# The start of an encoder trunk: second chunk of normed frames and a weight split moved ahead of reading out the first products, sums of squares moved from GpSimd to VectorE

## The chip, the cores and the metric

One Trainium2 chip, one program on 8 cores. Each core runs the same instructions on its own part of the frames, and the cores don't talk to each other. The metric is the device time of one launch in microseconds, that of the slowest core. A core has five engines with queues of their own: TensorE (matmuls, PE in the profile; PEld its weight loads), VectorE (DVE), ScalarE (ACT), GpSimd (POOL) and SyncE (SP, which here only issues DMAs). Each works its instructions off in order and waits on semaphores. 16 DMA engines move the data.

## What is computed

A trunk of two layers on 1024 prompt frames and 32 sample frames of width 1024, in fp32. The part that matters here is the very beginning: the modulation vector from `c`, the first norm, and the first products with the input projection of layer 0.

```python
def rmsnorm(x, g):
    y = x * lax.rsqrt(jnp.mean(x * x, axis=-1, keepdims=True) + EPS)
    return y * g

# layer 0
mod = jax.nn.silu(c) @ W['w_ada'][0] + W['b_ada'][0]
sh1, sc1, gt1, sh2, sc2, gt2 = jnp.split(mod, 6, axis=-1)
h = rmsnorm(x, g[0]) * (1 + sc1) + sh1
qa, ka, va, qkb, vb, ig, fg, og = jnp.split(h @ W['w_in_ab'][0], SPLIT_AB, axis=-1)
# ... attention over qa, ka, va; a matrix memory over qkb, vb, ig, fg, og; out projection
x = x + gt1 * rmsnorm(y, g[1])
x = x + gt2 * rmsnorm(swiglu(rmsnorm(x, g[2]) * (1 + sc2) + sh2, 0, W), g[3])
# layer 1 likewise, with another attention
```

## The kernel before

Frames lie as columns, the 1024 features as 8 blocks (k) of 128 partitions. Every product is made of three matmuls on rounded halves (fp32r): a tensor is split into a high half (a copy that rounds, made by ScalarE) and a low half (the rest, a subtraction on VectorE), and `hi*hi + lo*hi + hi*lo` is summed. This holds for the weights (`w_raw` -> `w_hi`, `w_lo`, lines 1515 and 2016) and for the normed frames (`h_hi` line 1562, `h_raw_in` line 2081, `h_lo` line 2021).

The weights come in tiles through a ring of 5 slots. SyncE issues their loads in the order of `TILES`, each as soon as the tile before it in the slot is used up. The tiles of the first products are 0 (`ka`), 1 (`va`), 2 to 5 (`qa`), 6 (`gates`), 7 to 10 (`vb`). `split_to(g)` splits all tiles up to g that aren't split yet, so a second call with the same g does nothing.

At the start of the core's queues SyncE issues the frames `x_late` (columns 512 to 1023), 8 pieces of modulation weights of 1 MB (`ada_first_w`), tiles 0 and 1, the frames `x_early`, then tiles 2 to 4. The first norm goes by chunks of 256 frames, in the order `N0_CHUNKS = (2, 3, 1, 0)`: squares on ScalarE (`n0_sq`, line 1544), a sum over 8 blocks by two adds (`n0_half`) and two matmuls with ones (`n0_sum`, line 932), the inverse root on ScalarE (`n0_root`, lines 1520 and 1522), the scaling of the frames on VectorE (`n0_norm`, line 2064), and then, in two halves of four k each, gain and shift with the split (`n0_h j q`, ScalarE line 1562, VectorE lines 2081 and 2021). Chunk 3 has eight ScalarE instructions a half and not four, as the sample frames in it have another modulation. The two adds are VectorE's for the first two chunks and GpSimd's (lines 759 and 761) for the last two.

A `unit` is one product of 256 to 512 columns: 24 matmuls on TensorE (lines 985 to 987) and a copy of the sums on ScalarE, its reading (`unit_read`, lines 1575 to 1581). Units go alternately into two PSUM banks, so unit u waits until unit u - 2 is read. Units 0 and 1 are `ka` and `va` on chunk 2, units 2 and 3 the same on chunk 3, 4 to 6 `qa` on columns 704 to 1023, 7 and 8 `ka` and `va` on chunk 1, 9 to 13 more of `qa`, 14 and 15 `gates`, which want all chunks. Within unit 2 the second four blocks wait for the second half of the chunk.

All five engines go through one list, `MIX0`, that `mixer0_schedule()` writes out, and each does its part of a step. So the order of this list is the order of instructions on every engine. A unit's splits follow a plan made ahead (`unit_plan`): unit 0 splits up to tile 0 before its sums are read and up to tile 1 after, unit 1 up to 2 and 3, unit 2 up to 4. GpSimd has its own code ahead of the list: its adds for the third chunk, four small loads (`cache_ak`, `cache_av`, `ka_keep`, `live`), its adds for the last chunk, a wait for all eight low halves (`n0_lo`), and then the loads of the attention's tables (`alibi` and two more, 1.8 MB) and of the next modulation weights (2 MB).

Of the kernel before, what the change touches and what calls it, by code (L numbers as in the profile page):

```python
# [8 lines left out]
ALU = mybir.AluOpType  # L9
# [148 lines left out]
def mixer0_schedule():  # L158

    order = []  # L160
    units = iter(range(UNIT["gates", 0, 0], len(UNITS)))

    ada = iter([("ada", g, k) if k < KD else ("ada_turn", g) for g in range(1, ADA_GROUPS) for k in range(KD + 1)])

    def unit(n=1):
        for _ in range(n):
            u = next(units, None)
            if u is not None:
                order.append(("unit", u))

    def ada_step(n=1):
        for _ in range(n):
            a = next(ada, None)
            if a is not None:
                order.append(a)
                if a[0] == "ada" and a[2] == KD - 1:
                    order.append(("ada_copy", a[1]))


    for j in range(2):  # L180
        order += [(n, j) for n in ("n0_sq", "n0_half", "n0_sum", "n0_root", "n0_norm")]
    order += [("ada_first",), ("n0_h", 0, 0), ("n0_h", 0, 1), ("unit", 0), ("n0_h", 1, 0), ("unit", 1), ("n0_h", 1, 1)]
    order += [("n0_sq", 2), ("n0_half", 2), ("unit", 2), ("unit", 3), ("n0_sum", 2), ("n0_root", 2), ("n0_norm", 2)]
    order += [("n0_sq", 3), ("n0_half", 3), ("unit", 4), ("n0_h", 2, 0), ("unit", 5), ("n0_h", 2, 1), ("n0_sum", 3), ("n0_root", 3)]
    order += [("unit", 6), ("n0_norm", 3), ("unit", 7), ("n0_h", 3, 0), ("unit", 8), ("n0_h", 3, 1), ("unit", 9), ("turn_va",)]
    order += [("unit", u) for u in range(10, UNIT["gates", 0, 0])]
    for i in range(A_STEPS + 3):
        if i < A_STEPS:
            order.append(("a_score", i))
        if i < 4 or i % 2 == 0:  # L190
            unit()
        if 1 <= i <= A_STEPS:
            order.append(("a_norm", i - 1))
        if 2 <= i < A_STEPS + 2:
            order.append(("a_turn", i - 2))
        if i == 2:
            order.append(("gate_a",))
        if i == 3:
            order.append(("gate_b",))
        if i == 5:  # L200
            order.append(("gate_c",))
        if i == 7:
            order.append(("gate_d",))
        if i == 9:
            order.append(("gate_e",))
        ada_step()
        if i >= 3:
            order.append(("a_out", i - 3))
        if i == A_STEPS:
            order.append(("conv_k", 0))  # L210

    order += [("sel", 0), ("conv_q", 0), ("silu_k", 0)]
    unit()
    order.append(("silu_q", 0))
    for h in range(H_B):
        last, more = h == H_B - 1, h + 1 < H_B
        order.append(("decay", h))
        if h:
            order.append(("b_norm", h - 1))
        unit(0 if last or h == 0 else 1)  # L220
        ada_step()
        unit()
        if h:
            order.append(("b_out", h - 1))
        order.append(("b_score", h))
        unit()
        ada_step(1)
        order.append(("b_query", h))
        ada_step(1)
        order.append(("b_keys", h))  # L230
        if more:
            order.append(("conv_k", h + 1))
        else:
            order.append(("o_parts", 0, 4))
        unit(not last)
        ada_step(1)
        order.append(("b_update", h))
        if more:
            order.append(("sel", h + 1))
        unit(not last)  # L240
        ada_step(2 * last)
        if more:
            order += [("conv_q", h + 1), ("silu_k", h + 1)]
        else:
            order.append(("o_parts", 4, KD - 1))
        ada_step(1 + last)
        order.append(("b_num", h))
        unit(not last)
        if more:
            order.append(("silu_q", h + 1))  # L250
        ada_step(1 if more else 40)
    order += [("b_norm", H_B - 1), ("b_out", H_B - 1)]
    assert next(units, None) is None and next(ada, None) is None
    return order


MIX0 = mixer0_schedule()


# [92 lines left out]
def build(nc, I, O):  # L352
    ctx = ExitStack()
    with ctx:
        def at(name, shape, offset, dt=F32):
            assert offset + 4 * int(np.prod(shape[1:])) <= 229368, name
            return nc.alloc_sbuf_tensor_at(name, shape, dt, offset=offset)
# [70 lines left out]
        sq_in = at("sq_in", [128, KD, 256], A0)  # L428
# [112 lines left out]
        S = {n: ctx.enter_context(nc.semaphore(n)) for n in names}  # L541
# [138 lines left out]
        def split_cols(g):  # L680

            return slice(512, 1024) if fast_up(g) else slice(0, tile_width(g))
# [70 lines left out]
        def _(pool):  # L753
            nc.gpsimd.memset(ones[:, :], 1.0).then_inc(S["ones_ok"], 1)
            nc.gpsimd.memset(eps_col[:, :], EPS).then_inc(S["eps_ok"], 1)

            def half_squares(j):
                pool.wait_ge(S["n0_sq"], j + 1)
                nc.gpsimd.tensor_tensor(sq_in[:, 0:4, :], sq_in[:, 0:4, :], sq_in[:, 4:8, :], ALU.add)
                pool.drain()  # L760
                nc.gpsimd.tensor_tensor(sq_in[:, 0:2, :], sq_in[:, 0:2, :], sq_in[:, 2:4, :], ALU.add).then_inc(S["n0_half"], 1)

            half_squares(2)
            for dst, name in ((cache_ak[:, :], "cache_ak"), (cache_av[:, :, :], "cache_av"), (ka_keep[:, :], "ka_keep"), (live[:, :, :], "live")):
                pool.dma_start(dst, I[name]).then_inc(S["masks_in"], 16)

            def ada_load(j):
                g, k = 1 + j // KD, j % KD
                pool.dma_start(ada_w[j % 2][:, :, :], I["ada"][g, k]).then_inc(ada_got[j % 2], 16)

            half_squares(3)
            pool.wait_ge(S["n0_lo"], 8)
            for dst, name in ((bias_a[:, :, :], "alibi"), (alibi_past[:, :, :], "alibi_past"), (mask_a[:, :, :], "mask_a")):
                pool.dma_start(dst, I[name]).then_inc(S["tables_in"], 16)
# [3 lines left out]
            for step in MIX0:  # L778
                if step[0] == "ada":
                    j = KD * (step[1] - 1) + step[2]  # L780
# [725 lines left out]
        def _(act):  # L1506
# [3 lines left out]
            def split_to(g):  # L1510
                while high[0] <= min(g, len(TILES) - 1):
                    t = high[0]
                    ws = split_cols(t)
                    act.wait_ge(w_loaded[SLOT[t]], 16 * USE[t])
                    A(w_hi[SLOT[t]][:, ws], w_raw[SLOT[t]][:, ws], ACT.Copy).then_inc(S["w_high"], 1)  # L1515
                    high[0] += 1
# [158 lines left out]
            def o_parts(k0, k1):  # L1675
                act.wait_ge(S["unit_pe"], len(UNITS))
                for k in range(k0, k1):
                    o_high(k)

            parts = dict(n0_h=n0_h, n0_sq=first_squares, n0_root=first_root, ada_first=lambda: split_to(0), unit=unit,  # L1680
                         a_score=a_score, a_turn=a_turn, a_out=a_out, gate_b=gate_b, gate_d=gate_d, silu_k=silu_k, silu_q=silu_q,
                         decay=decay, b_num=b_num, o_parts=o_parts)
            for step in MIX0:
# [239 lines left out]
            parts = dict(cunit=cunit, c_soft=c_soft, c_turn=c_turn, c_out=c_out, out1=out1)  # L1923
# [83 lines left out]
        def _(dve):  # L2007
            V = nc.vector
            low_made = [0]

            def split_to(g):
                while low_made[0] <= min(g, len(TILES) - 1):
                    t = low_made[0]
                    ws = split_cols(t)
                    dve.wait_ge(S["w_high"], t + 1)
                    V.tensor_tensor(w_lo[SLOT[t]][:, ws], w_raw[SLOT[t]][:, ws], w_hi[SLOT[t]][:, ws].bitcast(F32), ALU.subtract  # L2016
                                    ).then_inc(S["w_split"], 1)
                    low_made[0] += 1
# [45 lines left out]
                V.tensor_tensor(x_chunk(c), x_chunk(c), rstd_in[:, c:c + 1, :].to_broadcast([128, KD, 256]), ALU.mult).then_inc(S["n0_xn"], 1)  # L2064

            def n0_half(j):
                if j < 2:
                    dve.wait_ge(S["n0_sq"], j + 1)
                    V.tensor_tensor(sq_in[:, 0:4, :], sq_in[:, 0:4, :], sq_in[:, 4:8, :], ALU.add)
                    dve.drain()  # L2070
                    V.tensor_tensor(sq_in[:, 0:2, :], sq_in[:, 0:2, :], sq_in[:, 2:4, :], ALU.add).then_inc(S["n0_half"], 1)

            def n0_h(j, q):

# [239 lines left out]
            def o_parts(k0, k1):  # L2314
                for k in range(k0, k1):
                    o_low(k)

            parts = dict(n0_h=n0_h, ada_first=ada_first, n0_half=n0_half, n0_norm=first_normed, unit=unit, turn_va=turn_va, a_score=a_score, a_norm=a_norm, gate_a=gate_a, gate_b=gate_b, gate_c=gate_c, gate_d=gate_d,
                         gate_e=gate_e, conv_k=conv_k, conv_q=conv_q, sel=sel_rows, decay=decay, b_score=b_score, b_query=b_query, b_keys=b_keys, b_update=b_update, b_num=b_num,
                         b_norm=b_norm, b_out=b_out, ada_copy=ada_copy, ada_turn=ada_turn, o_parts=o_parts)  # L2320
            for step in MIX0:
# [234 lines left out]
            parts = dict(cunit=cunit, c_soft=c_soft, c_norm=c_norm, c_out=c_out, out1=out1)  # L2556
# [243 lines left out]
```

## Time and profile before

| | us |
|---|---|
| median of 2 runs (1335.62 to 1336.23) | 1335.93 |
| the profiled execution | 1334.06 |
| its span, first to last instruction, core 7 (the slowest) | 1332.3 |
| spans of the 8 cores | 1321.6 to 1332.3 |
| TensorE busy in the span | 1215.7 (91%) |
| VectorE busy | 756.5 (57%) |
| ScalarE busy | 627.4 (47%) |
| GpSimd busy | 157.7 (12%) |

All rows are of core 7 in the profiled execution, in us from the start of the span. The granted clock of TensorE is given as a share of 2.4 GHz: 1.00 or, at the lower level of 1.2 GHz, 0.50. A stretch with both shows a mean. In a timeline an instruction's row gives its start, its length, engine, line, operation, output and inputs; in brackets stands the engine's idle time before it and what ended it.

### The profile page before, as it was taken

How to read it: one execution, taken by the hardware profiler on the slowest of the kernel's cores; microseconds unless marked ns; L12 is line 12 of the kernel's file. 1: busy time of each engine (PE TensorE's matmuls, PEld its weight loads, DVE VectorE, ACT ScalarE, POOL GpSimd, SP SyncE). 2: the span in 40 equal slices, each digit the busy share in tenths (PEclk: the TensorE clock that was granted, in tenths of full speed). 3: DMA queues.
4: the chain of work that ended last, by engine and by line, in shares of the span. 5: the costliest groups of instructions: out<-in, count | busy, mean ns of one | idle time of the engine just before them, and what ended most of it. 6: DMA issues, size and time to landing. Idle time of an engine off the chain costs nothing.

```text
span 1332.3 us, 20809 instructions; the slowest of 8 cores (1321.6 to 1332.3 us)
## 1 busy us (share of the span) xinstructions
PE 1215.7 (91%) x8251; PEld 1082.8 (81%) x8251; DVE 756.5 (57%) x1357; ACT 627.4 (47%) x1267; POOL 157.7 (12%) x171
## 2 busy tenths in 40 slices
PE   2588999999998979999999999999798999989996
PEld 0385666687878969899999999999587888879996
DVE  2474453665554488777767660125831566577765
ACT  2363354433562576444444552225432454557765
POOL 0031000100000500000000000012510452100001
PEclk9689999999999999999999999999899999989998
DMA  8616446556464301222222212222333344338774
GB/s 261 203 31 220 170 154 230 200 165 203 152 188 120 109 31 32 79 80 96 81 78 95 89 61 76 78 94 95 95 116 118 108 135 150 105 134 253 251 241 148
DMA packets 44129, 177.40 MB, mean 133 GB/s; under 512 B 5104, under 2 KB 6560, under 8 KB 37632
## 3 DMA queue, kind: packets, MB, share of 16 engines
q1 hardware_dynamic: 33696, 116.65, 27.4%
q0 software_dynamic: 10336, 59.41, 13.4%
q8 instruction: 66, 1.08, 0.3%
q14 instruction: 31, 0.25, 0.1%
HBM read 172.96 MB, written 3.08 MB: 132 GB/s over the span
## 4 chain that ended last, share of the span: by engine, by line
PE 71%; DVE 9%; issue 7%; ACT 5%; DMA 3%; DVEq 2%; POOLq 1%; POOL 1%; ACTq 0%; SPq 0%
PE psum L1436 7%; PE psum L1226 6%; PE psum L921 6%; PE psum L1228 6%; PE psum L1227 6%; PE psum L922 6%; PE psum L923 6%; PE psum L1437 3%; DMA w_raw<-in_w 3%; PE psum L985 3%; PE psum L987 3%; PE psum L986 3%; PE psum L937 2%; DVE w_lo L2016 2%; PE psum L1397 1%
## 5 line engine op out<-in xcount | busy, mean ns | idle before, releaser
L2016 DVE TENSOR_TENSOR w_lo<-w_raw,w_hi 128x1024 fp32r<-128x1024 f32 (+2 forms) x202 | 237.7, 1185 | 305.8 <-ACT w_hi L1515 305.3
L1515 ACT ACTIVATE w_hi<-w_raw 128x1024 fp32r<-128x1024 f32 (+2 forms) x202 | 199.4, 994 | 122.7 <-DMA w_raw<-in_w 122.3
L985 PE MATMUL psum<-h_hi,w_hi 128*128 128x320 f32 (+4 forms) x320 | 110.5, 345 | 14.2 <-DVE h_lo L2021 8.8
L921 PE MATMUL psum<-ff_hi,w_hi 128*128 128x320 f32 x352 | 110.0, 312 | 2.2 <-DVE w_lo L2016 2.2
L922 PE MATMUL psum<-ff_lo,w_hi 128*128 128x320 f32 x352 | 109.8, 312 | 0.0
L923 PE MATMUL psum<-ff_hi,w_lo 128*128 128x320 f32 x352 | 109.5, 311 | 0.0
L986 PE MATMUL psum<-h_lo,w_hi 128*128 128x320 f32 (+4 forms) x320 | 107.0, 335 | 0.0
L987 PE MATMUL psum<-h_hi,w_lo 128*128 128x320 f32 (+4 forms) x320 | 106.7, 333 | 0.0
L1436 PE MATMUL psum<-h_hl,w_hi 128*128 128x320 f32 x352 | 92.9, 351 | 4.1 <-DVE h_hl L2021 3.5
L1437 PE MATMUL psum<-h_hl,w_lo 128*128 128x160 f32 x352 | 83.7, 238 | 0.0
L985 PEld LDWEIGHTS psum<-h_hi,w_hi 128*128 128x128 f32 (+1 forms) x320 | 61.6, 193 | 24.0 <-issue 8.5
L1226 PE MATMUL psum<-t_hi,s_hi 128*128 128x320 f32 x240 | 74.4, 310 | 1.2 <-DVE s_lo L2021 1.2
L1227 PE MATMUL psum<-t_lo,s_hi 128*128 128x320 f32 x240 | 74.2, 309 | 0.0
L1228 PE MATMUL psum<-t_hi,s_lo 128*128 128x320 f32 x240 | 74.2, 309 | 0.0
L1436 PEld LDWEIGHTS psum<-h_hl,w_hi 128*128 128x128 f32 x352 | 67.2, 191 | 5.0 <-issue 3.9
L921 PEld LDWEIGHTS psum<-ff_hi,w_hi 128*128 128x128 f32 x352 | 66.9, 190 | 2.7 <-DVE w_lo L2016 2.5
L1437 PEld LDWEIGHTS psum<-h_hl,w_lo 128*128 128x128 f32 x352 | 68.4, 194 | 0.0
L923 PEld LDWEIGHTS psum<-ff_hi,w_lo 128*128 128x128 f32 x352 | 66.9, 190 | 0.0
L922 PEld LDWEIGHTS psum<-ff_lo,w_hi 128*128 128x128 f32 x352 | 66.7, 190 | 0.2
L987 PEld LDWEIGHTS psum<-h_hi,w_lo 128*128 128x128 f32 (+1 forms) x320 | 61.6, 192 | 5.0
L986 PEld LDWEIGHTS psum<-h_lo,w_hi 128*128 128x128 f32 (+1 forms) x320 | 61.8, 193 | 4.2
L921 PE MATMUL psum<-h_hi,w_hi 128*128 128x320 f32 (+1 forms) x192 | 59.0, 307 | 2.5 <-DVE w_lo L2016 1.7
(371 smaller groups left out, 3179.1 us busy)
## 6 DMA issues: line engine op xcount, KB each, us to landing
w_raw<-in_w SPq DMA_DIRECT2D x167, 512.0 KB, 4.5
ada_w<-in_ada POOLq DMA_DIRECT2D x40, 1024.0 KB, 6.5
w_raw<-in_w SPq DMA_DIRECT2D x34, 448.0 KB, 3.7
ada_first_w<-in_ada SPq DMA_DIRECT2D x8, 1024.0 KB, 24.4
bias_c<-in_relbias POOLq DMA_DIRECT2D x8, 640.0 KB, 6.5
x<-in_x POOLq DMA_DIRECT2D x1, 2560.0 KB, 16.9
x_late<-in_x SPq DMA_DIRECT2D x1, 2048.0 KB, 14.8
x_early<-in_x SPq DMA_DIRECT2D x1, 2048.0 KB, 35.9
```

What stands on the lines that cost most here:

```text
L921: mm(out, tile(w_hi, g, kk), hi, start=first, stop=False)
L922: mm(out, tile(w_hi, g, kk), lo, start=False, stop=False)
L923: return mm(out, tile(w_lo, g, kk), hi, start=False, stop=last)
L985: mm(*args, wh, hi, start=k == 0, stop=False)
L986: mm(*args, wh, lo, start=False, stop=False)
L987: last = mm(*args, wl, hi, start=False, stop=k == KD - 1)
L1226: mm(out, wh[:, ws], hh[:, kk], start=first and kk == 0, stop=False, skip_group_check=not first)
L1227: mm(out, wh[:, ws], hl[:, kk], start=False, stop=False, skip_group_check=not first)
L1436: mm(out[:, 0:2 * TAIL], tile(w_hi, g, kk), hl, start=first, stop=False)
L1437: return mm(out[:, 0:TAIL], tile(w_lo, g, kk), hl[:, 0:TAIL], start=False, stop=last)
L1515: A(w_hi[SLOT[t]][:, ws], w_raw[SLOT[t]][:, ws], ACT.Copy).then_inc(S["w_high"], 1)
L2016: V.tensor_tensor(w_lo[SLOT[t]][:, ws], w_raw[SLOT[t]][:, ws], w_hi[SLOT[t]][:, ws].bitcast(F32), ALU.subtract).then_inc(S["w_split"], 1)
```

## The change

In the list, `n0_h 1 0` and `n0_h 1 1` (the normed frames of chunk 3) come together ahead of `unit 0`, with `first_splits 1` (tile 1) ahead of them. `n0_sq 2` and `n0_half 2` follow `unit 0`, ahead of `unit 1`, and `first_splits 2` stands between `unit 1` and `unit 2`. ScalarE and VectorE get the new step `first_splits`, which is their `split_to`. All adds of squares are VectorE's, and GpSimd's are gone, so nothing stands ahead of its four small loads.

```diff
-    order += [("ada_first",), ("n0_h", 0, 0), ("n0_h", 0, 1), ("unit", 0), ("n0_h", 1, 0), ("unit", 1), ("n0_h", 1, 1)]
-    order += [("n0_sq", 2), ("n0_half", 2), ("unit", 2), ("unit", 3), ("n0_sum", 2), ("n0_root", 2), ("n0_norm", 2)]
+    order += [("ada_first",), ("n0_h", 0, 0), ("n0_h", 0, 1), ("first_splits", 1), ("n0_h", 1, 0), ("n0_h", 1, 1), ("unit", 0)]
+    order += [("n0_sq", 2), ("n0_half", 2), ("unit", 1), ("first_splits", 2), ("unit", 2), ("unit", 3), ("n0_sum", 2), ("n0_root", 2), ("n0_norm", 2)]
     order += [("n0_sq", 3), ("n0_half", 3), ("unit", 4), ("n0_h", 2, 0), ("unit", 5), ("n0_h", 2, 1), ("n0_sum", 3), ("n0_root", 3)]
...
-            def half_squares(j):
-                pool.wait_ge(S["n0_sq"], j + 1)
-                nc.gpsimd.tensor_tensor(sq_in[:, 0:4, :], sq_in[:, 0:4, :], sq_in[:, 4:8, :], ALU.add)
-                pool.drain()
-                nc.gpsimd.tensor_tensor(sq_in[:, 0:2, :], sq_in[:, 0:2, :], sq_in[:, 2:4, :], ALU.add).then_inc(S["n0_half"], 1)
-
-            half_squares(2)
             for dst, name in ((cache_ak[:, :], "cache_ak"), (cache_av[:, :, :], "cache_av"), (ka_keep[:, :], "ka_keep"), (live[:, :, :], "live")):
                 pool.dma_start(dst, I[name]).then_inc(S["masks_in"], 16)
...
-            half_squares(3)
             pool.wait_ge(S["n0_lo"], 8)
...
-            parts = dict(n0_h=n0_h, n0_sq=first_squares, n0_root=first_root, ada_first=lambda: split_to(0), unit=unit,
+            parts = dict(first_splits=split_to, n0_h=n0_h, n0_sq=first_squares, n0_root=first_root, ada_first=lambda: split_to(0), unit=unit,
...
             def n0_half(j):
-                if j < 2:
-                    dve.wait_ge(S["n0_sq"], j + 1)
-                    V.tensor_tensor(sq_in[:, 0:4, :], sq_in[:, 0:4, :], sq_in[:, 4:8, :], ALU.add)
-                    dve.drain()
-                    V.tensor_tensor(sq_in[:, 0:2, :], sq_in[:, 0:2, :], sq_in[:, 2:4, :], ALU.add).then_inc(S["n0_half"], 1)
+                dve.wait_ge(S["n0_sq"], j + 1)
+                V.tensor_tensor(sq_in[:, 0:4, :], sq_in[:, 0:4, :], sq_in[:, 4:8, :], ALU.add)
+                dve.drain()
+                V.tensor_tensor(sq_in[:, 0:2, :], sq_in[:, 0:2, :], sq_in[:, 2:4, :], ALU.add).then_inc(S["n0_half"], 1)
```

## Rows read from the trace of the kernel before

**Rows 1.** TensorE's timeline: start, length, operation, idle time before it.

```profile
42.81 3.60 PE L937 MATMUL psum<-ada_first_w,silu_c 128*2 128x512 f32 x16 [5.28 <-DMA ada_first_w<-in_ada]
...
59.52 0.58 PE L985 MATMUL psum<-h_hi,w_hi 128*128 128x256 f32 x1 [2.68 <-DVE w_lo L2016]
...
71.47 0.58 PE L985 MATMUL psum<-h_hi,w_hi 128*128 128x256 f32 x1 [4.67 <-DVE h_lo L2021]
...
77.86 1.03 PE L932 MATMUL psum<-sq_in,ones 128*128 128x256 f32 x4
...
118.51 0.39 PE L985 MATMUL psum<-h_hi,w_hi 128*8 128x512 f32 x1 [2.73 <-ACT o_raw L1579]
```

**Rows 2.** ScalarE's timeline; columns as before.

```profile
48.72 4.06 ACT L1562 ACTIVATE h_hi<-x_late,mod,pre_scale 128x256 fp32r<-128x256 f32 x8 [7.96 <-DVE pre_scale L2057]
56.88 0.39 ACT L1575 ACTIVATE k_a<-psum 128x256 f32<-128x256 f32 x1 [4.10 <-PE psum L987]
57.16 1.05 ACT L1515 ACTIVATE w_hi<-w_raw 128x1024 fp32r<-128x1024 f32 x1
58.10 3.48 ACT L1562 ACTIVATE h_hi<-x_late,mod,pre_scale 128x256 fp32r<-128x256 f32 x8
...
69.66 1.90 ACT L1544 ACTIVATE sq_in<-x_early 128x2048 f32<-128x2048 f32 x1
```

**Rows 3.** Issue of tile 1's load, and its time to landing.

```profile
12.84 4.65 SPq L725 DMA_DIRECT2D w_raw<-in_w  x1
...
DMA to landing us min/median/max: 31.7/31.7/31.7
```

**Rows 4.** VectorE's timeline; columns as before.

```profile
25.84 1.22 DVE L2069 TENSOR_TENSOR sq_in<-sq_in 128x1024 f32<-128x1024 f32 x1
27.14 0.69 DVE L2071 TENSOR_TENSOR sq_in<-sq_in 128x512 f32<-128x512 f32 x1
...
53.62 1.22 DVE L2021 TENSOR_TENSOR h_lo<-h_raw_in,h_hi 128x1024 fp32r<-128x1024 f32 x1
58.24 1.22 DVE L2016 TENSOR_TENSOR w_lo<-w_raw,w_hi 128x1024 fp32r<-128x1024 f32 x1 [3.40 <-ACT w_hi L1515]
59.56 2.38 DVE L2081 TENSOR_SCALAR h_raw_in<-x_late,pre_scale,mod 128x256 f32<-128x256 f32 x8
62.02 1.23 DVE L2021 TENSOR_TENSOR h_lo<-h_raw_in,h_hi 128x1024 fp32r<-128x1024 f32 x1
```

**Rows 5.** Stretches: busy time and count per engine; last granted clock, DMA share, GB/s.

```profile
60.00:65.60 5.60, 5.60 (x28) 5.60 (x28) 4.22 (x9) 3.02 (x8) 0.00 (x0) 0.50 0.00 0
71.40:76.00 4.60, 4.53 (x21) 4.53 (x22) 2.58 (x2) 1.49 (x3) 4.22 (x2) 0.50 0.00 0
90.00:95.00 5.00, 5.00 (x42) 5.00 (x41) 4.25 (x6) 1.39 (x4) 0.00 (x0) 1.00 0.00 0
115.00:120.00 5.00, 2.27 (x12) 0.93 (x12) 1.22 (x1) 1.38 (x2) 0.00 (x0) 1.00 0.97 301
```

**Rows 6.** Waits of TensorE, 14 to 150 us: total, times, longest.

```profile
PE psum L932 <- POOL sq_in L761: 0.6, 1, 0.6
```

**Rows 7.** VectorE's scalings of x_early: count, ns min/median/max, first and last start.

```profile
L2081 DVE TENSOR_SCALAR h_raw_in<-x_early,pre_scale,mod x16: 403/410/2332, 82.3 to 100.9; 128x256 f32<-128x256 f32 x16
```

**Rows 8.** GpSimd's timeline; columns as before.

```profile
76.17 0.71 POOL L765 DMA_DIRECT2D cache_ak<-in_cache_ak  x1
...
81.79 2.71 POOL L759 TENSOR_TENSOR sq_in<-sq_in 128x1024 f32<-128x1024 f32 x1 [3.32 <-ACT sq_in L1544]
...
102.91 0.55 POOL L774 DMA_DIRECT2D bias_a<-in_alibi  x1 [16.48 <-DVE h_lo L2021]
```

**Rows 9.** Stretches for the DMA engines; last two columns their share and GB/s.

```profile
36.00:40.00 4.00, 1.52 (x16) 0.21 (x8) 0.00 (x0) 0.29 (x1) 0.00 (x0) 1.00 1.00 347
75.00:80.00 5.00, 5.00 (x35) 4.89 (x34) 0.17 (x2) 1.39 (x4) 3.47 (x5) 0.90 0.36 85
```

**Rows 10.** ScalarE's timeline in the stretch behind unit 11.

```profile
117.08 1.06 ACT L1515 ACTIVATE w_hi<-w_raw 128x1024 fp32r<-128x1024 f32 x1 [8.49 <-DMA w_raw<-in_w]
```

More of the change, by code:

```diff
@@ L2316, in o_parts @@
                     o_low(k)
-            parts = dict(n0_h=n0_h, ada_first=ada_first, n0_half=n0_half, n0_norm=first_normed, unit=unit, turn_va=turn_va, a_score=a_score, a_norm=a_norm, gate_a=gate_a, gate_b=gate_b, gate_c=gate_c, gate_d=gate_d,
+            parts = dict(first_splits=split_to, n0_h=n0_h, ada_first=ada_first, n0_half=n0_half, n0_norm=first_normed, unit=unit, turn_va=turn_va, a_score=a_score, a_norm=a_norm, gate_a=gate_a, gate_b=gate_b, gate_c=gate_c, gate_d=gate_d,
                          gate_e=gate_e, conv_k=conv_k, conv_q=conv_q, sel=sel_rows, decay=decay, b_score=b_score, b_query=b_query, b_keys=b_keys, b_update=b_update, b_num=b_num,
```

## The prediction

> **What bounds the kernel now.** I read TensorE's timeline for the first 125 us and took down where it waits, then ScalarE's and VectorE's beside it for what it waited on, then stretches for its clock and for the DMA engines. Up to 42.81 the DMA engines set the pace: the last wait for the first modulation weights, 5.28 us, ends there [rows 1]. After that TensorE has two idle gaps that memory does not explain. Unit 1 stands for 2.68 us until 59.52 for the low half of weight tile 1, and unit 2 for 4.67 us until 71.47 for the last low frames of the second chunk [rows 1]. Both have one cause, the order on ScalarE. Its copy of unit 0's sums at 56.88 stands ahead of the high half of tile 1 (57.16) and of the second chunk's high frames (58.10, the second half only after unit 1) [rows 2]. The tile was there: issued at 12.84, landed 31.7 us later, at 44.5 [rows 3]. VectorE follows the same order, with `w_lo` 1 only at 58.24 [rows 4].
>
> **The chunk and the split that move.** `first_splits 1` and both halves of chunk 3 now follow chunk 2 at once. ScalarE ends chunk 2 at 48.72 + 4.06 = 52.78, splits tile 1 (1.05) to 53.83 and makes the two halves (3.48 each) by 57.31 and 60.79 [rows 2]. VectorE ends chunk 2 at 53.62 + 1.22 = 54.84, makes `w_lo` 1 by 56.06, and then takes the steps it took before: 1.32 from the split to the scalings, 2.46 from those to the low half [rows 4]. So the first low half starts at 56.16 + 2.46 = 58.62, the next scalings 1.32 later at 59.94, and the last low half runs from 62.40 to 63.63. Both find ScalarE's part done. Unit 2 had this half at 71.47 [rows 1]: **7.8 us earlier**.
>
> TensorE runs unit 1 straight after unit 0 (56.9): 24 matmuls at 0.119 us (42 in 5.0 us at the full clock [rows 5]) end at 59.8. Unit 2 then meets a wait the change adds: unit 0's sums are read only after ScalarE's 60.79, so at 61.2 (0.39 for the copy), and unit 2 may not start before. Queued behind it on TensorE are units 2 to 9. It costs nothing: the first half of unit 2 (12 matmuls, 1.4 us at the full clock and 2.6 at half, from 21 in 4.53 us [rows 5]) ends at 62.6 or 63.8, and the second waits for 63.63 anyway. Without that cover it would cost up to 1.4 us.
>
> **The clock.** From 71.47 the 36 matmuls of half of unit 2 and all of unit 3 took 77.86 - 71.47 = 6.4 us [rows 1], because the granted clock was 0.50, the lower level of 1.2 GHz, until 76 after the idle 4.67 us [rows 5]. At the full clock they take 36 x 0.119 = 4.3. The new order leaves gaps of about 1.4 and 1.0 us in this place. After an idle 2.73 us, until 118.51, the clock stayed at 1.00, while after a like 2.68 us unit 1 ran at half [rows 1, 5]. So short gaps may or may not cost it. I take no fall, **2.1 us gained**; the other end is all 36 at half clock, 7.8 us, a loss of 1.4.
>
> **The adds.** GpSimd's two adds for each of chunks 1 and 0 go to VectorE, where a pair takes from 25.84 to 27.83, 2.0 us [rows 4]. Chunk 1's squares (1.9 us [rows 2]) are ready at 61.2 + 1.9 = 63.1, VectorE is free at 63.63, so the adds end at 65.6. The sum on TensorE wants them at 63.63 + 4.3 = 67.9: covered, with 2.3 us to spare. Behind them on VectorE stand the splits of tiles 2, 3 and 4 (1.22 each), ready at 66.9, 68.1 and 69.3; unit 4 wants tile 2 at 68.6 and each later unit 3.5 us after the one before, so they are covered too, by 1.7 us at the tightest. For chunk 0, TensorE waited 0.6 us for GpSimd [rows 6]; VectorE's pair is 2.0 us long where GpSimd's first add alone took 2.71 [rows 8], so I take **0.6 us gained** (0 if it ends no earlier). In exchange 2.0 us stand on VectorE between `n0_norm 2` and `n0_h 2`. Something returns there: of 16 scalings one took 2.33 us where the middle one takes 0.41 [rows 7]; they begin at 82.3, while GpSimd's add ran from 81.79 for 2.71 us [rows 8]. That gives back at least 1.9 of the 2.0, so unit 7, which did not wait for its low frames before, still should not.
>
> The Trainium skill (GPSIMD Engine Reference, Specifications) says that GpSimd shares its SBUF interfaces with VectorE, with contention when VectorE is in a 2-port mode or reads two SBUF tensors. The stretched scaling agrees. By it the moved adds are nearly free on VectorE; without it they are 2.0 us longer on that chain, which is the second rival below.
>
> **What `first_splits 2` does.** Nothing. Unit 1 already asks for tile 2 at its start and tile 3 at its end, and it comes before `first_splits 2` in the list.
>
> **GpSimd's queue.** With the adds gone nothing stands ahead of its four small loads (`cache_ak`, `cache_av`, `ka_keep`, `live`, 416 KB). They were issued from 76.17 on [rows 8], into idle DMA engines; now they go out at about 1 us, in front of the modulation weights for which TensorE waits until 42.81. Alone they took 0.36 x 5.0 = 1.8 us of all 16 engines [rows 9]; that is the upper end. The lower is zero, if they fit into the start, before the engines are full. As bytes at the rate of the full stretch (347 GB/s at a share of 1.00 [rows 9]) they are 0.426 MB / 347 GB/s = 1.2 us. I take that, **1.2 us lost**, since it is the row of the stretch that they displace. GpSimd's next wait, for all eight low halves, now stands first, so the tables after it go out when these are ready.
>
> The Trainium skill (DMA: Bandwidth & Descriptors, Queues, rings and completion order) says that each DMA engine takes turns between the queues that have work, a packet at a time. That speaks against this change: a queue of its own does not make the four loads free. By a queue that costs nothing the gain would be 10.5, by turns it is 9.3.
>
> **The sum.** 7.8 + 2.1 + 0.6 - 1.2 = **9.3 us**. Past unit 3 the order is as before, and TensorE runs units 4 to 11 without another wait. Then comes a stretch on DMA: the tables go out at 102.91 after the last low half [rows 8], and ScalarE waits 8.49 us for tile 8, until 117.08 [rows 10]. Both ends of it hang on work that moves: the tables on the low halves, tiles 8 and 9 on units 10 and 11. So it is late next, but it moves along. Everything behind it is started by progress and not by the clock on the wall. The profiled execution took 1334.06 us, 1.9 below the median; from it the sum gives 1324.8. From the median, 1335.9 - 9.3 = **1326.6 us**.
>
> **Rivals.** First, **the clock falls** in the gaps: the 36 matmuls take between 6.4 (as before) and 7.8 us, the gain is 5.8 to 7.2 and the time 1328.7 to 1330.1. For it: 2.68 us were enough once. Against it: the same idle time ahead of 118.51 left the clock alone, and these gaps are half as long. 0.22.
>
> Second, **VectorE becomes the bound**: it carries two more pairs, 4.0 us, on the chain from the sums to the low frames, and nothing returns. If all of it shows, the gain is 5.3 and the time 1330.6; if only chunk 0's pair, 7.3 and 1328.6. Against it: the stretched scaling, and 2.3 us of cover for the first pair. 0.12.
>
> Third, **the gain is handed back** in the table stretch, which is limited by transfers. If tile 9 lands no earlier, the time is 1335.9; if half is lost, 1331. Against it: the tables are issued by the low halves. 0.08.
>
> Fourth, **slower than before**: the four loads at the front hold back the modulation weights, and with them everything. Their price would have to pass 10.5 us from the place where TensorE waits until 42.81; at 15 us the time would be 1340.4. That is eight times what they took alone [rows 9]. 0.03.
>
> **How the numbers follow.** The forecast has 0.55, with 1324 to 1329 as its own range. The range takes in the first two rivals, the ends of the loads' price, and some 0.3% of scatter, 4 us, between executions: 1321 to 1333. Outside are most of the third rival, the fourth and some scatter. A measurement here tells about 2% from no change, 26.7 us, and no case comes near: faster 0.01, within 0.98, slower 0.01.
>
> **What would show it.** In the profile of the changed kernel: unit 1 without a wait, at the full clock; the fourth low half ending near 65 (63.6 and the loads' delay) where unit 2 had it at 71.47; unit 2 waiting once for unit 0's read; the first sum of chunk 1 at about 69; no scaling longer than 0.6 us; the last wait for modulation weights ending near 44; the tables issued near 94 and tile 8's high half near 108. I am wrong if unit 1 or tile 1's split stalls on something I took as ready, if the modulation weights come over 2 us late, or if the prologue gains 9 us and the end of the kernel does not.

## The result, and the profile after

| | before | changed |
|---|---|---|
| median, us | 1335.62 (13 runs) | 1324.2 (14 runs) |
| ratio, 95% interval | | 0.9908 [0.9887, 0.993] |
| profiled execution, us | 1334.06 | 1326.77 |
| its span (slowest core) | 1332.3 (core 7) | 1325.0 (core 5) |

The kernel is 0.9% faster, 11.4 us by the medians; 1326.6 was forecast, in 1321 to 1333. In some executions cores of a die run a long stretch at a lower granted clock: the ratios leave these out, the medians without them are 1334.97 and 1324.08 (10.9 us apart), and the times of loads_first (1340.73) and split_only (1344.06) below, single executions with two such cores each, are not used. The slowest core is another one, and the cores differ in when unit 0 can start (by 1.4 us before, by 3.7 in the changed kernel), so rows of one core show the order of events and means over the 8 cores the sizes. The means are taken from the same rows in each core's timeline.

TensorE in the changed kernel, core 5 (start, length, operation, idle time before it and what ended it), answering to [rows 1]:

```profile
45.23 3.59 PE L929 MATMUL psum<-ada_first_w,silu_c 128*2 128x512 f32 x16 [4.96 <-DMA ada_first_w<-in_ada]
...
60.06 0.36 PE L977 MATMUL psum<-h_hi,w_hi 128*128 128x256 f32 x1
...
63.25 0.39 PE L977 MATMUL psum<-h_hi,w_hi 128*128 128x256 f32 x1
...
66.03 0.39 PE L977 MATMUL psum<-h_hi,w_hi 128*128 128x256 f32 x1 [1.07 <-DVE h_lo L2013]
...
70.44 1.03 PE L924 MATMUL psum<-sq_in,ones 128*128 128x256 f32 x4
...
109.56 0.40 PE L977 MATMUL psum<-h_hi,w_hi 128*8 128x512 f32 x1 [2.02 <-ACT o_raw L1571]
```

The modulation weights come 2.4 us later on this core than on core 7 before. After them the wait of 2.68 us for `w_lo` is gone (unit 1 starts at 60.06, unit 2 at 63.25, both without a wait), and that of 4.67 us for the last low frames is 1.07. ScalarE and VectorE in the same stretch show why, answering to [rows 2, 4]:

```profile
51.16 4.06 ACT L1554 ACTIVATE h_hi<-x_late,mod,pre_scale 128x256 fp32r<-128x256 f32 x8 [7.60 <-DVE pre_scale L2049]
55.12 1.04 ACT L1507 ACTIVATE w_hi<-w_raw 128x1024 fp32r<-128x1024 f32 x1
56.06 6.87 ACT L1554 ACTIVATE h_hi<-x_late,mod,pre_scale 128x256 fp32r<-128x256 f32 x16
62.84 0.36 ACT L1567 ACTIVATE k_a<-psum 128x256 f32<-128x256 f32 x1
63.10 1.90 ACT L1536 ACTIVATE sq_in<-x_early 128x2048 f32<-128x2048 f32 x1
```

```profile
57.19 1.22 DVE L2008 TENSOR_TENSOR w_lo<-w_raw,w_hi 128x1024 fp32r<-128x1024 f32 x1
58.51 2.38 DVE L2072 TENSOR_SCALAR h_raw_in<-x_late,pre_scale,mod 128x256 f32<-128x256 f32 x8
60.96 1.23 DVE L2013 TENSOR_TENSOR h_lo<-h_raw_in,h_hi 128x1024 fp32r<-128x1024 f32 x1
62.28 2.39 DVE L2072 TENSOR_SCALAR h_raw_in<-x_late,pre_scale,mod 128x256 f32<-128x256 f32 x8
64.75 1.23 DVE L2013 TENSOR_TENSOR h_lo<-h_raw_in,h_hi 128x1024 fp32r<-128x1024 f32 x1
65.89 1.22 DVE L2060 TENSOR_TENSOR sq_in<-sq_in 128x1024 f32<-128x1024 f32 x1
67.59 0.69 DVE L2062 TENSOR_TENSOR sq_in<-sq_in 128x512 f32<-128x512 f32 x1 [0.48 <-issue]
```

VectorE runs without a wait from the split to the last low half, which ends at 65.98. Stretches of core 5 (last columns: granted clock, DMA share, GB/s), answering to [rows 5]:

```profile
56.00:60.00 4.00, 4.00 (x20) 3.92 (x19) 3.78 (x7) 3.93 (x11) 0.00 (x0) 0.50 0.25 101
60.00:64.00 4.00, 3.92 (x32) 3.72 (x31) 3.75 (x11) 3.93 (x10) 0.00 (x0) 0.97 0.00 0
64.00:70.40 6.40, 5.33 (x44) 5.12 (x44) 5.84 (x9) 4.38 (x6) 0.00 (x0) 1.00 0.00 1
```

The clock rises with the start of unit 1 and is at its upper level through the idle 1.07 us and in units 2 and 3. Next the scalings of the early frames, answering to [rows 7], GpSimd's timeline [rows 8] and ScalarE's wait for tile 8 [rows 10]:

```profile
L2072 DVE TENSOR_SCALAR h_raw_in<-x_early,pre_scale,mod x16: 405/409/415, 76.8 to 93.2; 128x256 f32<-128x256 f32 x16
```

```profile
1.30 0.71 POOL L758 DMA_DIRECT2D cache_ak<-in_cache_ak  x1 [0.33 <-issue]
...
95.16 0.56 POOL L766 DMA_DIRECT2D bias_a<-in_alibi  x1 [91.56 <-DVE h_lo L2013]
```

```profile
108.13 1.06 ACT L1507 ACTIVATE w_hi<-w_raw 128x1024 fp32r<-128x1024 f32 x1 [7.78 <-DMA w_raw<-in_w]
```

No scaling is stretched any more, the small loads go out at 1.30, and the tables and tile 8 come 7.8 and 9.0 us earlier than on core 7 before; the stretch between them is 13.0 us and was 14.2 there.

### The profile page after: what moved, and what is told of

Read it like the earlier page. It is cut to its first block, busy times and chain, and to the rows that moved or that the text cites. A ratio compares the mean times of both kernels' runs of the same rounds, so it can differ in the third digit from the quotient of the medians.

```text
span 1325.0 us, 20809 instructions; the slowest of 8 cores (1307.3 to 1325.0 us)
## 1 busy us (share of the span) xinstructions
PE 1210.7 (91%) x8251; PEld 1077.1 (81%) x8251; DVE 756.6 (57%) x1361; ACT 627.7 (47%) x1267; POOL 148.8 (11%) x167
## 4 chain that ended last, share of the span: by engine, by line
PE 71%; DVE 10%; DMA 8%; ACT 5%; issue 2%; DVEq 2%; SPq 1%; POOLq 1%; ACTq 1%; POOL 0%
PE psum L1428 6%; PE psum L913 6%; PE psum L914 6%; PE psum L915 6%; PE psum L1218 6%; PE psum L1219 6%; PE psum L1220 6%; DMA w_raw<-in_w 4%; PE psum L977 3%; PE psum L979 3%; PE psum L978 3%; PE psum L1429 3%; PE psum L929 2%; DMA ada_first_w<-in_ada 2%; DVE w_lo L2008 2%
```

## The experiments

The table has the mean over 8 cores of four intervals and of one time, in us. The first column depends on the modulation weights alone, the second on the order on ScalarE and VectorE, the third on the clock (in no_split also on the wait for tile 1's split), the fourth on the adds.

| kernel | unit 0 starts | to the end of the fourth low half | to the sum of chunk 1 | to the sum of chunk 0 | tables issued at |
|---|---|---|---|---|---|
| before | 51.94 | 19.14 | 6.22 | 8.61 | 102.42 |
| changed | 53.03 | 11.33 | 4.47 | 7.91 | 92.97 |
| order_only | 52.03 | 11.33 | 4.56 | 8.71 | 93.15 |
| adds_only | 51.84 | 19.06 | 6.15 | 7.91 | 101.22 |
| loads_first | 53.99 | 18.81 | 6.27 | 8.32 | 104.24 |
| loads_late | 51.62 | 11.33 | 4.47 | 7.91 | 91.73 |
| loads_x4 | 57.54 | 11.34 | 4.46 | 7.91 | 98.04 |
| no_split | 52.38 | 10.20 | 11.76 | 7.91 | 98.47 |
| split_only | 52.29 | 16.06 | 6.60 | 8.61 | 99.97 |
| changed_again | 52.41 | 11.32 | 4.47 | 7.91 | 92.42 |
| loads_late_again | 51.28 | 11.33 | 4.47 | 7.91 | 91.36 |
| tables_thin | 52.45 | 11.32 | 4.47 | 7.91 | 92.39 |

The theory is the sum of the prediction: the order on ScalarE and VectorE, and with it the clock, makes the gain; the adds help a little, the loads at the front cost a little. The rivals are that the adds leaving GpSimd make it, and that the loads are free.

**order_only: the new order without the rest.** Before, with the two lines of the list and `first_splits` of the change:

```diff
-    order += [("ada_first",), ("n0_h", 0, 0), ("n0_h", 0, 1), ("unit", 0), ("n0_h", 1, 0), ("unit", 1), ("n0_h", 1, 1)]
+    order += [("ada_first",), ("n0_h", 0, 0), ("n0_h", 0, 1), ("first_splits", 1), ("n0_h", 1, 0), ("n0_h", 1, 1), ("unit", 0)]
...
+            parts = dict(first_splits=split_to, n0_h=n0_h, ...
```

> The new order of the list alone: GpSimd keeps its adds and its four loads stand behind the first of them. All marks are means over the 8 cores; before, unit 0 starts at 51.9, the sum of chunk 1 at 77.3, the tables go out at 102.4; after the change at 53.0, 68.8 and 93.0. By my theory (order 7.8, clock 1.8, adds 0.7, loads -1.1) unit 0 stays near 51.9, the sum of chunk 1 comes near 68.0 (GpSimd's pair of 4.6 us is ready just as TensorE wants it), the sum of chunk 0 8.6 us after it as before, the tables near 93, and the kernel is 9 to 10 us faster than before, near 1326. By the rival that the gain comes with the adds leaving GpSimd (VectorE no longer stretched) it is under 3 us faster and the sum of chunk 1 comes after 74.

Measured: 1324.4 against 1334.76, ratio 0.9909 [0.9882, 0.9937], and all marks within 0.2 us of the expectation. The order alone makes the gain. The rest of the columns are those of before: the sum of chunk 0 still waits for GpSimd (first row, total, times and longest), and a scaling is still stretched (second row):

```profile
PE psum L932 <- POOL sq_in L761: 0.5, 1, 0.5
```

```profile
L2081 DVE TENSOR_SCALAR h_raw_in<-x_early,pre_scale,mod x16: 401/409/2329, 73.2 to 92.3; 128x256 f32<-128x256 f32 x16
```

**adds_only: the adds without the rest.** Before, with VectorE's `n0_half` of the change, and

```diff
-            half_squares(2)
+            pool.wait_ge(S["n0_sq"], 3)
             for dst, name in ((cache_ak[:, :], "cache_ak"), ...
...
-            half_squares(3)
```

> The old order, with all adds on VectorE; GpSimd waits for the third chunk's squares ahead of its four loads, so these go out near 72 as before. By my theory unit 0 and the sum of chunk 1 stay near 51.9 and 77.3, the sum of chunk 0 comes 7.9 us after it and not 8.6, no scaling is longer than 0.6 us, and the kernel is 0.7 us faster, which no time can show. By the rival that the adds make the gain the tables go out 5 us or more earlier than 102.4.

Measured: the sum of chunk 0 comes after 7.91 and not 8.61, the tables 1.2 us earlier and not 5. The longest scaling is 0.416 us:

```profile
L2073 DVE TENSOR_SCALAR h_raw_in<-x_early,pre_scale,mod x16: 405/411/416, 84.6 to 100.5; 128x256 f32<-128x256 f32 x16
```

The one execution took 1331.1, with 1334.76 the median of before beside it; 3.7 us is more than the columns show, and one execution doesn't tell 1 from 4. The adds are a minor term.

**loads_first: GpSimd's loads at the front, nothing else.**

```diff
-            half_squares(2)
             for dst, name in ((cache_ak[:, :], "cache_ak"), ...
                 pool.dma_start(dst, I[name]).then_inc(S["masks_in"], 16)
+            half_squares(2)
```

> The kernel before with one move: GpSimd's four loads are issued ahead of its adds, so at about 1 us. By my theory they take 1.1 us from the modulation weights: unit 0 starts near 53.0 and all marks behind it come 1.1 us later than before. If a queue of their own made them free, unit 0 stays at 51.9; if they cost what they took alone, it is 53.7 or later.

Measured: unit 0 at 53.99, 2.05 us later than before. By the expectation this falls to the upper bound (53.7 or later) and not to my 53.0; it is one execution, and the starts of one kernel differ by over half a us between executions (53.03 and 52.41 for the changed kernel), so loads_x4 has to tell the size.

**loads_late: the change with the loads held back.**

```diff
+            pool.wait_ge(S["n0_sq"], 3)
             for dst, name in ((cache_ak[:, :], "cache_ak"), ...
```

> The changed kernel with GpSimd waiting for the third chunk's squares ahead of its four loads. By my theory unit 0 returns to 51.9, the sum of chunk 1 comes near 67.7, the tables near 91.9, and the kernel is about 1 us faster than the changed one, near 1323 and 10 to 13 us faster than before. If the loads at the front are free, all marks stay where the changed kernel has them (53.0, 68.8, 93.0).

Measured: unit 0 at 51.62, the sum of chunk 1 at 67.42, the tables at 91.73, as expected. The ratio to before, 0.9889 [0.9831, 0.9948], can't tell it from the changed kernel.

**loads_x4: the disputed cost four times.**

```diff
+            for again in range(4):
+                if again:
+                    pool.wait_ge(S["masks_in"], 64 * again)
                 for dst, name in ((cache_ak[:, :], "cache_ak"), ...
...
-                dve.wait_ge(S["masks_in"], 64)
+                dve.wait_ge(S["masks_in"], 256)
```

> The changed kernel with its four small loads issued four times over at the start (GpSimd waits for one set before the next, VectorE for all), so 1.7 MB and not 0.4 in front of the modulation weights; the same values land in the same places. From the mean starts of unit 0 in the runs so far, 53.03 and 53.99 with one set at the front and 51.94, 52.03, 51.84 and 51.62 with none, a set costs about 1.6 us. If that is DMA time taken from the modulation weights, three more sets cost about 4.9 us: unit 0 near 58.2, all behind it as much later, the kernel near 1329. If the difference was chance between executions, unit 0 stays at 52 to 54.

Measured: unit 0 at 57.54, 1329.59 in one execution. TensorE's last wait for the modulation weights (core 4) ends 5.6 us later than in [rows 1]:

```profile
48.42 3.35 PE L932 MATMUL psum<-ada_first_w,silu_c 128*2 128x512 f32 x16 [7.71 <-DMA ada_first_w<-in_ada]
```

The seven kernels with late loads start unit 0 at 51.92 in the mean (51.28 to 52.45), so four sets cost 5.6 us, 1.4 each. The four with one set at the front start it at 52.95 (52.38 to 53.99), 1.0 later. Of one set the starts alone don't show the cost, as the two ranges touch (52.45 and 52.38); four sets lie 5 us above both. So the cost is real, it grows with what is loaded, and one set is between 1.0 and 1.4 us.

**no_split: the frames ahead without the split of tile 1.**

```diff
-    order += [("ada_first",), ("n0_h", 0, 0), ("n0_h", 0, 1), ("first_splits", 1), ("n0_h", 1, 0), ("n0_h", 1, 1), ("unit", 0)]
+    order += [("ada_first",), ("n0_h", 0, 0), ("n0_h", 0, 1), ("n0_h", 1, 0), ("n0_h", 1, 1), ("unit", 0)]
```

> The changed kernel without first_splits 1: chunk 3's frames are made ahead of reading unit 0, but tile 1 is split only behind that reading. Measured from unit 0's start to the sum of chunk 1, before is 25.4 us and the changed kernel 15.8. By my theory the split is part of the gain, not a detail: its low half comes at 11.6 after unit 0's start, TensorE stands idle for nearly 7 us, the clock falls, and units 1 to 3 take some 11 to 13 us from there, so 23 to 25 in all; the kernel is within 2 us of before. If the frames alone make the gain, 17 to 18 in all, and the kernel is 7 to 8 us faster than before.

Measured: 22.0 us from unit 0 to the sum of chunk 1, between the two expectations and nearer to mine; I had the clock rise later than it does. 1330.31 in one execution, with 1332.05 before. On core 7 unit 1 now stands 5.75 us for `w_lo` and starts at half clock:

```profile
65.77 0.58 PE L977 MATMUL psum<-h_hi,w_hi 128*128 128x256 f32 x1 [5.75 <-DVE w_lo L2008]
...
76.49 1.03 PE L924 MATMUL psum<-sq_in,ones 128*128 128x256 f32 x4
```

```profile
66.00:70.00 4.00, 4.00 (x20) 4.00 (x21) 2.67 (x3) 0.00 (x0) 0.00 (x0) 0.50 0.01 2
```

**split_only: the split of tile 1 without the frames.** Before, with

```diff
-    order += [("ada_first",), ("n0_h", 0, 0), ("n0_h", 0, 1), ("unit", 0), ("n0_h", 1, 0), ("unit", 1), ("n0_h", 1, 1)]
+    order += [("ada_first",), ("n0_h", 0, 0), ("n0_h", 0, 1), ("first_splits", 1), ("unit", 0), ("n0_h", 1, 0), ("unit", 1), ("n0_h", 1, 1)]
```

> The kernel before with first_splits 1 ahead of unit 0 and nothing else: chunk 3's frames, GpSimd's adds and loads stay where they are. By my theory unit 1 follows unit 0 without a wait, ScalarE needn't wait for unit 1 any more, the fourth low half comes 16.1 us after unit 0's start (before 19.1, changed 11.3), TensorE then still stands idle over 4 us ahead of it, the clock falls, and the 36 matmuls behind take 6.2 us as before; 22.3 us from unit 0 to the sum of chunk 1 against 25.4, 3 us faster than before. If the frames alone make the gain, it stays at 25.

Measured: 16.06 and 22.7 us, against 16.1 and 22.3. TensorE (core 0) still has two gaps, and its clock falls:

```profile
63.25 0.36 PE L985 MATMUL psum<-h_hi,w_hi 128*128 128x256 f32 x1 [2.32 <-DVE h_lo L2021]
69.21 0.58 PE L985 MATMUL psum<-h_hi,w_hi 128*128 128x256 f32 x1 [4.02 <-DVE h_lo L2021]
76.03 1.03 PE L932 MATMUL psum<-sq_in,ones 128*128 128x256 f32 x4
```

```profile
62.00:66.00 4.00, 1.94 (x12) 1.67 (x12) 3.90 (x5) 3.98 (x7) 0.00 (x0) 0.81 0.00 0
66.00:70.00 4.00, 0.79 (x3) 0.79 (x4) 3.00 (x8) 3.96 (x6) 0.75 (x1) 0.50 0.00 2
70.00:74.00 4.00, 4.00 (x21) 4.00 (x20) 2.55 (x1) 0.50 (x2) 3.86 (x3) 0.50 0.00 0
```

From unit 0 to the sum of chunk 1 the split alone saves 25.4 - 22.7 = 2.7 us, the frames alone 25.4 - 22.0 = 3.4, both together 25.4 - 15.8 = 9.6. Each alone leaves at least one long wait in place, and the low clock with it.

**changed_again, loads_late_again: once more, side by side.** No edit.

> The changed kernel once more, beside the next two. By my theory 9 to 12 us faster than before; unit 0 starts at 53 to 54 (mean of 8 cores), 1.5 us later than in kernels with late loads.

> The changed kernel with late loads once more. By my theory unit 0 starts at 51.6 to 52.1 and the kernel is about 1.5 us faster than the changed one, which times of this scatter hardly show; if the loads at the front are free, unit 0 starts where the changed kernel has it.

Measured: ratios to before 0.9921 [0.9906, 0.9937] and 0.9916 [0.9902, 0.9929], unit 0 at 52.41 and 51.28. The changed kernel's start is 0.6 us earlier than I expected, the loads' cost 1.1 us in this pair, and the times don't separate the two kernels.

**tables_thin: less in the way of tiles 8 and 9.** Late loads, and

```diff
+            pool.dma_start(mask_a[:, :, :], I["mask_a"]).then_inc(S["tables_in"], 16)
...
-            for dst, name in ((bias_a[:, :, :], "alibi"), (alibi_past[:, :, :], "alibi_past"), (mask_a[:, :, :], "mask_a")):
+            for dst, name in ((bias_a[:, :, :], "alibi"), (alibi_past[:, :, :], "alibi_past")):
...
-            ada_load(1)
...
                     pool.dma_start(O["av"], v_at[:, S0 - KA0:]).then_inc(S["stored"], 16)
+                    pool.wait_ge(S["unit_read"], UNIT["qa", 3, 1] + 1)
+                    ada_load(1)
```

> Late loads, and a thinner stretch of transfers behind the last low half: the mask (0.3 MB) is loaded with the four small loads and the second piece of the next modulation weights (1 MB) waits for the reading of unit 12. My account says that this stretch, late next in the changed kernel, is bound by 3.8 MB of GpSimd's loads against tiles 8 and 9. From the issue of the tables to the transposes of the gates the runs so far took 44.7 to 45.5 us; with 1.3 MB less in the way it should be 42 to 44, no more than the some 3.6 us that TensorE waits there, and the kernel 3 to 5 us faster than the changed one, near 1320. By the rival that the stretch is bound by something else it stays at 45 and the time is that of late loads.

Measured: 1322.01 us and a ratio of 0.9896 [0.9882, 0.9909], beside 0.9921 for the changed kernel in the same batch, so some 3.3 us faster than it; the intervals touch, and loads_late had 0.9889 in another batch. From the tables to the transposes of the gates it takes 136.0 - 92.4 = 43.6 us, where the two kernels beside it take 45.1 and 45.3. The wait for tile 8 is about as long as it was, that for tile 9 shrinks: on core 6 it is 1.76 us (4.12 in the changed kernel), and in the mean of the cores 0.7 (3.7).

```profile
105.42 1.06 ACT L1510 ACTIVATE w_hi<-w_raw 128x1024 fp32r<-128x1024 f32 x1 [7.51 <-DMA w_raw<-in_w]
108.56 1.06 ACT L1510 ACTIVATE w_hi<-w_raw 128x1024 fp32r<-128x1024 f32 x1 [1.76 <-DMA w_raw<-in_w]
```

With fewer bytes in the way the stretch is 1.5 us shorter, so transfers bound it at least in part, as said. These 1.5 us are less than the gain in time, whose rest may be scatter.

## Why the prediction held, step by step

| step | forecast | measured (means of 8 cores) |
|---|---|---|
| chunk 3's frames and tile 1's split ahead | 7.8 | 19.14 - 11.33 = 7.81 |
| clock in units 2 and 3 | 2.1 | 6.22 - 4.47 = 1.75 |
| chunk 0's adds | 0.6 | 8.61 - 7.91 = 0.70 |
| small loads at the front | -1.2 | -1.09 in this pair; 1.0 to 1.4 over all runs |
| sum | 9.3 | 9.2 at the sum of chunk 0, 9.45 at the tables |

That the sum agrees to 0.1 us is in part luck: the clock term came 0.35 smaller, the adds and the loads each 0.1 better.

**The order** came out as the durations said: VectorE's steps between the low halves did not change, only what stood between them. order_only shows that nothing else is needed for this term and the next, and no_split and split_only that the two moves need each other.

**The clock** stayed up in every one of 48 core records of the six kernels with this full order and no extra loads, with gaps of up to 1.15 us ahead of unit 2 and of about 1.1 us within it. The first rival is refuted. The term is 0.35 smaller since I sized it on core 7, where these matmuls took 6.4 us; the mean of the cores is 6.2, and at the full clock they take 4.47 and not 4.3. One step missed: I took the end of unit 0 (56.9) from core 7, where the clock rose in the middle of it. On core 5 all of unit 0 ran at half clock (0.50 from 56 to 60), so unit 1 started only at 60.06, 5.4 us after unit 0 and not 4.7. From there it ran at the full clock, as forecast. The delay cost nothing, as unit 2 had to wait for unit 0's reading until 63.20 anyway, and that new wait was covered, as forecast.

**VectorE** did not become the bound: the second rival is refuted by the fourth column, which is 7.91 in every kernel with the adds on it, and by unit 7, which has no wait. That the stretched scaling comes from GpSimd's add and goes with it is shown by order_only (2.329 us at the most) and adds_only (0.416), and agrees with the shared SBUF interfaces that the Trainium skill (GPSIMD Engine Reference, Specifications) states.

**The loads** are not free: one set costs 1.0 us by the means, four cost 5.6. That the bytes set the price and not the number of packets is not shown, as both grew together. Taking the bytes at the rate of the full stretch came out within 0.2 us. Between the two slowest cores the weights come 2.4 us later, past the 2 us that the prediction named as a sign of being wrong; but core 5 is with core 4 the latest of the changed kernel, and by the means it is 1.09. The landing times agree with the turns between queues that the Trainium skill (DMA: Bandwidth & Descriptors, Queues, rings and completion order) describes: `cache_ak` landed 2.7 us after its issue on core 7 before (DMA share 0.36), and 5.4 on core 5 of the changed kernel (0.34 up to 4 us, 0.81 from 4 to 8). The fourth rival needed over 10.5 us, more than seven times this price.

**The stretch of tables** moved along: 9.45 us earlier at its start, 147.5 - 137.7 = 9.8 at the transposes of the gates behind it. The third rival is refuted. `first_splits 2` does nothing: tile 2 is split by then, and both kernels make 202 splits.

**The time** fell by 10.9 to 11.4 us and not 9.3. No term of the start accounts for the difference. In the profiled pair the last matmuls with `ff_hl`, at the end of the kernel, start 1316.6 - 1304.4 = 12.2 us earlier (means of 8 cores), but in changed_again it is 1316.6 - 1307.2 = 9.4 with as much gained at the start, so executions differ by this much behind the prologue. From the transposes of the gates to these matmuls the ten profiled executions whose times are used take 1165.8 to 1171.3 us, in no order that follows the changes. The 9.3 us (0.9930) lie at the edge of the first interval and inside that of changed_again. What makes this scatter stays open.

## What to carry to other kernels

An engine that serves two masters in one queue, here ScalarE with reading sums and making the next operands, should make first what the waiting engine wants next, as long as the reading it delays is itself covered; find the operand that a stalled unit waits for and follow it back to what stands ahead of it in that queue. Two waits in series hide each other's worth: removing either alone gave 2.7 and 3.4 us, both 9.6. Work that is dropped from an engine's queue lets everything behind it start earlier, DMA issues too, and these then land in the stretch that can least use them.

## What the runs showed that I had not expected

Idle gaps and the clock: gaps of 1.1 us, even two of them 1.7 us apart, never took the granted clock down in these runs, while the gaps of split_only (2.32 and then 4.02 us) did, and of two single gaps of about 2.7 us before the change one did and one did not [rows 1, 5]. The length of the gap alone does not decide: in loads_first the same 2.68 us ahead of unit 1 left the clock at 1.00 on core 3, while on the other seven cores at least half of unit 1 ran at half clock. The last of the small loads, 32 KB, took 11.4 us to land at the start of the changed kernel (core 5, 8.5 to 11.4 over the cores) and 2.6 before (core 7): beside the weights' queue this one was served, but slowly.
